# Weight splits moved from GpSimd to ScalarE and VectorE in the state-space part, intra products first, causal mask in the exponent

## What was changed

In the state-space part the splits of units 2 to 54 go from GpSimd to ScalarE (high part) and VectorE (remainder), at fixed places of their programs; GpSimd begins with unit 55. In `chunk_out` the four intra products of a chunk run first, the two products with the old state after them. The causal mask is now 0 or -10000 and enters as the second operand of the minimum that forms the decay's exponent; the product of C-B with the mask, and its buffer, are gone, and decay is multiplied with C-B straight from PSUM. ScalarE's and VectorE's loops over the groups 1 to 6 are written out.

```diff
+U_POOL = U_WOUT + 6
+def ssd_unit(g, j):
+    return U_SSD + 6 * (g + 1) + j
 # GpSimd
-    pool.memset(m.causal[:, :], 1.0).then_inc(S.consts, 1)
+    pool.memset(m.causal[:, :], 0.0).then_inc(S.consts, 1)
-    pool.affine_select(out=m.causal[:, :], in_=m.causal[:, :], compare_op=ALU.is_ge, fill=0.0, base=0,
+    pool.affine_select(out=m.causal[:, :], in_=m.causal[:, :], compare_op=ALU.is_ge, fill=MASKED, base=0,
-    pool.wait_ge(S.w_ready, 2)
-    for u in range(2, 5):
+    pool.wait_ge(S.w_ready, U_POOL)
+    for u in range(U_POOL, U_POOL + 2):
         split_one(u)
-    run(5, (U_FFN0 - 5) // RING)
+    run(U_POOL + 2, (U_FFN0 - U_POOL - 2) // RING)
 # TensorE, chunk_out
-        for j in range(2):
-            for p in range(2):
-                e = 2 * j + p
-                last = mm(yb[p * HD:(p + 1) * HD, j * Q:j * Q + q], m.xdt[0:q, k, e * HD:(e + 1) * HD],
-                          m.dec[0:q, k, e, 0:q], start=True, stop=True)
-            if n > 0:
+        for e in range(HPG):
+            j, p = e // 2, e % 2
+            last = mm(yb[p * HD:(p + 1) * HD, j * Q:j * Q + q], m.xdt[0:q, k, e * HD:(e + 1) * HD],
+                      m.dec[0:q, k, e, 0:q], start=True, stop=True)
+        if n > 0:
+            for j in range(2):
                 last = mm(yb[:, (2 + j) * Q:(2 + j) * Q + q], h[:, j * P:(j + 1) * P], m.act[:, 1, t0:t0 + q],
                           start=True, stop=True)
 # ScalarE
+    def weight_hi(u):
+        act.wait_ge(S.w_hi, u)
+        act.wait_ge(m.w_in[u % RING], 16 * (u // RING + 1))
+        f(m.wh[:, u % RING], m.wraw[:, u % RING], ACT.Copy).then_inc(S.w_hi, 1)
...
         exp_acum(g)
+        weight_hi(ssd_unit(g, 1))
+        weight_hi(ssd_unit(g, 2))
         for n in range(2, 5):
...
             if n == 3 and not first:
                 round_y(g - 1)
+            weight_hi(ssd_unit(g, n + 1))
...
         if more:
+            weight_hi(ssd_unit(g + 1, 0))
             silu_conv(g + 1)
 # VectorE
+    def weight_lo(u):
+        s = u % RING
+        dve.wait_ge(S.w_ready, u)
+        dve.wait_ge(S.w_hi, u + 1)
+        tt(m.wl[:, s], m.wraw[:, s], m.wh[:, s], ALU.subtract).then_inc(S.w_ready, 1)
...
-    conv(0, 0)
-    conv(0, 1)
-    conv(0, 2)
+    for j in range(3):
+        conv(0, j)
+        weight_lo(4 + j)
...
         for e in range(HPG):
-            last = ts(m.dec[0:q, k, e, 0:q], m.acb[0:q, e, t0:t0 + q], m.gac[0:q, ORDER[n], e:e + 1], 0.0,
-                      ALU.subtract, ALU.min)
+            last = stt(m.dec[0:q, k, e, 0:q], m.acb[0:q, e, t0:t0 + q], m.gac[0:q, ORDER[n], e:e + 1],
+                       m.causal[0:q, 0:q], ALU.subtract, ALU.min)
...
-        tt(m.cbm[0:q, k, 0:q], b[0:q, 0:q], m.causal[0:q, 0:q], ALU.mult).then_inc(S.cbm_ready, 1)
...
-        tt(dec, dec, repeat(m.cbm[0:q, k, 0:q], HPG), ALU.mult).then_inc(S.m_ready, 1)
+        tt(dec, dec, repeat(b[0:q, 0:q], HPG), ALU.mult).then_inc(S.m_ready, 1)
...
         before(g, 0)
         before(g, 1)
         if not first:
+            weight_lo(ssd_unit(g, 0))
             window(g)
...
         operands(g, 1)
+        weight_lo(ssd_unit(g, 1))
+        weight_lo(ssd_unit(g, 2))
...
         nxt(0)
+        weight_lo(ssd_unit(g, 3))
...
         operands(g, 4)
+        weight_lo(ssd_unit(g, 4))
         if not first:
             split(g - 1)
+        weight_lo(ssd_unit(g, 5))
         nxt(2)
...
-    with dve.Fori(1, GROUPS - 1) as g:
+    for g in range(1, GROUPS - 1):
         group(g, True)
```

More of the change, by code:

```diff
@@ L29 @@
 EPS = 1e-5
+MASKED = -1e4
 BLK = 128
@@ L137, in __init__ @@
         self.s1_done = sem("s1_done")
-        self.cbm_ready = sem("cbm_ready")
         self.xw_ready = sem("xw_ready")
@@ L303, in __init__ @@
         self.btok = put("btok", [P, 2, NST])
-        self.cbm = put("cbm", [P, 2, Q])
         self.xdt = put("xdt", [P, 2, HPG * HD])
@@ L950, in scalar_program @@
         x_round(k)
+    weight_hi(2)
+    weight_hi(3)
     act.wait_ge(S.pv_in, 16)
@@ L1035, in scalar_program @@
     raw_tile(0, 0, U_SSD)
+    weight_hi(4)
     raw_tile(0, 1, U_SSD + 1)
+    weight_hi(5)
     act.wait_ge(S.dt_dve, DT_STEPS)
@@ L1043, in scalar_program @@
     raw_tile(0, 2, U_SSD + 2)
+    weight_hi(6)
     raw_tile(0, 3, U_SSD + 3)
+    weight_hi(7)
     act.wait_ge(S.consts, 6)
@@ L1085, in scalar_program @@
     group(0, True, first=True)
-    with act.Fori(1, GROUPS - 1) as g:
+    for g in range(1, GROUPS - 1):
         group(g, True)
@@ L1134, in layer_norm_deferred @@
         f(m.rstd[:, :, :], m.msq[:, :, :], ACT.Exp, scale=-0.5).then_inc(S.d_rstd, 1)
[L1136 to L1140, removed]
     def early_bias(k):
@@ L1251, in scalar_program @@
     early_bias(1)
-    v_weight_hi(U_V + 2)
+    weight_hi(U_V + 2)
     normed_tile(2)
-    v_weight_hi(U_V + 3)
+    weight_hi(U_V + 3)
     for k in range(3, 6):
@@ L1330, in vector_program @@
         x_low(k)
+    weight_lo(2)
+    weight_lo(3)
     dve.wait_ge(S.x_lo, KT)
@@ L1437, in vector_program @@
     conv(0, 3)
+    weight_lo(7)
     window(0)
@@ L1445, in before @@
         if n == 0:
+            dve.wait_ge(S.consts, 6)
             dve.wait_ge(S.acb_in, 16 * g + 16)
@@ L1462, in operands @@
         dve.wait_ge(S.s1_done, 5 * g + (n + 1))
-        dve.wait_ge(S.consts, 6)
-        tt(m.cbm[0:q, k, 0:q], b[0:q, 0:q], m.causal[0:q, 0:q], ALU.mult).then_inc(S.cbm_ready, 1)
         cp(m.btok[0:q, k, :], b[0:q, P:2 * P])
@@ L1471, in operands @@
         dve.wait_ge(S.dec_exp, 5 * g + (n + 1))
-        dve.wait_ge(S.cbm_ready, 5 * g + (n + 1))
         dec = m.dec[0:q, k, :, 0:q]
-        tt(dec, dec, repeat(m.cbm[0:q, k, 0:q], HPG), ALU.mult).then_inc(S.m_ready, 1)
+        tt(dec, dec, repeat(b[0:q, 0:q], HPG), ALU.mult).then_inc(S.m_ready, 1)
     def after(g, n):
@@ L1719, in early_gate_second @@
         tt(ta, ta, m.rstd[:, :, :], ALU.mult).then_inc(S.early_t, 1)
[L1721 to L1726, removed]
     def centred_tile(k):
@@ L1885, in vector_program @@
         if k == 4:
-            v_weight_lo(U_V + 2)
+            weight_lo(U_V + 2)
         elif k == 5:
@@ L1889, in vector_program @@
         elif k == 6:
-            v_weight_lo(U_V + 3)
+            weight_lo(U_V + 3)
     normed_lo(KT - 1)
```

## The computation

```python
proj = x @ w_in                       # z, x, B, C, dt; then causal conv + silu on x, B, C
def step(h, inp):                     # one chunk
    xc, dac, bc, cc = inp
    acum = jnp.cumsum(dac, axis=1)
    seg = acum[:, :, None] - acum[:, None, :]
    decay = jnp.exp(jnp.where(causal, seg, -jnp.inf))
    cb = jnp.einsum('btgn,bsgn->btsg', cc, bc)
    y_diag = jnp.einsum('btsg,btsgr,bsgrp->btgrp', cb, decay, xc)
    y_off = jnp.einsum('btgn,bgrpn,btgr->btgrp', cc, h, jnp.exp(acum))
    a_last = acum[:, -1]
    w_in = jnp.exp(a_last[:, None] - acum)
    h_new = h * jnp.exp(a_last)[..., None, None] + jnp.einsum('bsgn,bsgr,bsgrp->bgrpn', bc, w_in, xc)
    return h_new, y_diag + y_off
```

## The kernel as it stood

| | |
|---|---|
| time, median of 3 runs (lowest to highest) | 1716.01 us (1713.54 to 1722.2) |
| the profiled execution: own time, span | 1715.31 us, 1713.6 us |
| busy over the span: PE, DVE, POOL, ACT | 98%, 56%, 52%, 27% |
| granted TensorE clock | 0.997 |
| stretch 160 to 205 us (state-space part), busy of 45 us: PE, DVE, POOL, ACT | 45.00, 42.40, 19.24, 15.96 |
| waits of PE for other engines from 0 to 440 us | 8.1 us (first x tile), 1.4 us (silu of the first group) |
| gate product on DVE (128x1152), mean; split of y on DVE (128x1152), mean | 3022 ns, 1346 ns |

### Profiler output for the unedited kernel

One profiled execution on the slowest core, in us unless ns is written; L12 is line 12 of the kernel. 1 busy time (PEld: TensorE's weight loads), 2 busy tenths in 40 slices (PEclk: granted clock), 3 DMA queues, 4 the chain that ended last, 5 costly groups with the idle time before them and its releaser, 6 DMA issues.

```text
span 1713.6 us, 31874 instructions
## 1 busy us (share of the span) xinstructions
PE 1686.4 (98%) x12252; PEld 1625.2 (95%) x12252; DVE 951.7 (56%) x1664; ACT 467.9 (27%) x816; POOL 897.4 (52%) x736
## 2 busy tenths in 40 slices
PE   8999999999999999999999999999999999999996
PEld 8899999999999999999999888999999999999996
DVE  6999999998846451222315733987255431313226
ACT  3344334444213340211202512111024420302105
POOL 4544444444455655555555265444556555555552
PEclk9999999999999999999999999999999999999998
DMA  5133322233222222222222322222222222222222
GB/s 189 69 105 101 99 94 98 68 99 99 70 77 85 74 85 86 75 85 86 79 81 77 127 85 81 66 68 77 81 80 82 79 86 84 77 86 86 75 86 68
DMA packets 45564, 148.03 MB, mean 86 GB/s; under 512 B 7200, under 2 KB 12704, under 8 KB 44320
## 3 DMA queue, kind: packets, MB, share of 16 engines
q1 hardware_dynamic: 37312, 130.50, 22.9%
q10 hardware_dynamic: 8160, 16.18, 2.9%
HBM read 141.50 MB, written 5.15 MB: 86 GB/s over the span
## 4 chain that ended last, share of the span: by engine, by line
PE 70%; DVE 2%; ACT 1%; issue 0%; ACTq 0%; DVEq 0%
PE ps L596 21%; PE ps L597 21%; PE ps L598 21%; PE ps L845 2%; PE ps L846 2%; PE ps L847 2%; PE ps L899 1%; DVE s L1630 0%; PE ps L900 0%; PE ps L855 0%; PE ps L856 0%; PE ps L901 0%; ACT r L1198 0%; DVE na L1795 0%; DVE vm L1942 0%
## 5 line engine op out<-in xcount | busy, mean ns | idle before, releaser
L596 PE MATMUL ps<-xh,wh 128*128 128x288 f32 (+1 forms) x1968 | 586.9, 298 | 8.1 <-DVE xl L1318 8.1
L518 POOL TENSOR_TENSOR wl<-wraw,wh 128x1024 fp32r<-128x1024 f32 x237 | 582.5, 2458 | 19.8
L598 PE MATMUL ps<-xh,wl 128*128 128x288 f32 (+1 forms) x1968 | 584.0, 297 | 0.0
L597 PE MATMUL ps<-xl,wh 128*128 128x288 f32 (+1 forms) x1968 | 583.9, 297 | 0.0
L596 PE MATMUL ps<-h,wh 128*128 128x288 f32 x1632 | 482.6, 296 | 0.0
L598 PE MATMUL ps<-h,wl 128*128 128x288 f32 x1632 | 480.9, 295 | 0.0
L597 PE MATMUL ps<-h,wh 128*128 128x288 f32 x1632 | 480.5, 294 | 0.0
L515 POOL TENSOR_TENSOR tick<-tick 128x1 f32<-128x1 f32 x237 | 56.0, 236 | 730.3 <-DMA wraw<-wstream 730.3
L596 PEld LDWEIGHTS ps<-xh,wh 128*128 128x128 f32 x1968 | 373.0, 190 | 8.4 <-DVE wl L1321 8.1
L598 PEld LDWEIGHTS ps<-xh,wl 128*128 128x128 f32 x1968 | 372.1, 189 | 0.0
L597 PEld LDWEIGHTS ps<-xl,wh 128*128 128x128 f32 x1968 | 371.8, 189 | 0.2
(11 more groups left out here) (243 smaller groups left out, 1705.2 us busy)
## 6 DMA issues: line engine op xcount, KB each, us to landing
wraw<-wstream SPq DMA_DIRECT2D x241, 512.0 KB, 3.4
acb<-acum_scratch ACTq DMA_DIRECT2D x8, 1152.0 KB, 6.8
out_y<-r SPq DMA_DIRECT2D x8, 288.0 KB, 2.3
xr<-x SPq DMA_DIRECT2D x3, 576.0 KB, 8.5
hs<-ssm_in ACTq DMA_DIRECT2D x8, 128.0 KB, 6.6
out_ssm_s<-hsn ACTq DMA_DIRECT2D x8, 128.0 KB, 5.9
out_ssm_p<-hp ACTq DMA_DIRECT2D x8, 128.0 KB, 1.9
bb<-bias_v ACTq DMA_DIRECT2D x1, 1024.0 KB, 4.9
```

What stands on the lines that cost most here:

```text
L518: pool.tensor_tensor(m.wl[:, s], m.wraw[:, s], m.wh[:, s], ALU.subtract).then_inc(S.w_ready, 1)
L596: mm(out, w_hi, x[0], start=start, stop=False)
L597: mm(out, w_hi, x[1], start=False, stop=False)
L598: return mm(out, w_lo, x[0], start=False, stop=stop)
```

## A guess before measuring

TensorE was taken to bound the kernel where the change acts; the product order's 8 to 11 us, nearly all on the path, gave 1716 - 10 = 1706 us, range 1699 to 1715. The first group might lose or gain about 1 us.

## Measured

Run time went up by 0.56%.

The changed kernel took 1725.62 us (1724.86 to 1727.05), the kernel before 1717.36 us beside it. The ratio is 1.0056, 95% interval 1.0046 to 1.0066: slower by half a per cent, where 1706 us was forecast.

What follows compares the result with a forecast made beforehand.

Steps and rivals of the forecast that it cites:

- TensorE's order: In chunk_out, one switch out and back less saves 0.25 to 0.35 us in each of 32 chunks, 8 to 11 us.
- The two differences that it read: TensorE in chunk_out: L768 before an intra product 0.41 us, otherwise 0.33; second four intra records 0.37 after a switch, otherwise 0.22.
- VectorE gets lighter: Per group, VectorE gains 7.3 us of remainders; decay products return about 4.4, gate some 1.7, first exponents about as much; mask products go.
- The rival that was named: VectorE's products stay slow and it sets the pace: 3 to 4 us in each of 7 groups, about 1728 us; slower 0.07.

## Afterwards

### Why the prediction was wrong

**The main cause.** The change made VectorE wait for ScalarE inside a group. VectorE's program forms the remainders of units 1 and 2 before the output of chunk 0, and ScalarE formed their high parts only behind 6.5 us of root-mean-square, table loads and exponentials. VectorE stood 5.5 us in each of the groups 1 to 7, and everything it did later in the group came later; in the groups 1 to 6 the decay product of the fourth chunk then came 1.5 us after TensorE wanted it. VectorE and ScalarE formed a loop: 16.9 us of ScalarE from the gate product to the two high parts and 35.8 us of VectorE from there to the next gate product, 52.75 us a group, where TensorE alone needs 49.84. With the two high parts moved ahead of the root-mean-square, and nothing else, the kernel took 1707.75 us instead of 1725.62.

**What held: TensorE's order.** The prediction took 8 to 11 us for running the four intra products of a chunk together. The two differences that it read add up to 0.23 us a chunk, and it put 0.25 to 0.35; one chunk fell from 1.48 to 1.14 us, 0.34 us, at the upper end. With the two high parts moved ahead, so that TensorE is not made to wait, a group fell from 51.17 to 49.84 us, 1.33 us for four chunks. The Trainium skill (TensorEngine Tiling (Array Packing), Key Properties) says that a change of the tiling mode drains TensorE; the trace agrees: in one chunk of the kernel before the weight loads stand 0.33, 0.17, 0.12 and 0.17 us at the four changes between full and half width, in one of the kernel after 0.33 and 0.17 us at the two that are left. In the changed kernel the gain could not reach the end: with the old order put back it took 1727.8 us, only 2.2 more, because the groups kept their 52.8 us.

**What held: VectorE gets lighter.** The prediction expected the six remainders a group (7.3 us) to be paid by products that no longer run beside GpSimd. In one group VectorE's busy time went from 48.4 to 45.1 us. The gate product went from a mean of 2923 ns over the eight groups (the table of the profile before has 3022) to 1349 in the first seven, the decay product of a full chunk from 1494 to 677. One row was misread: the decay product of 0.68 us that the prediction took for one without GpSimd ran from 60.32 to 61.00 us, and a subtraction of GpSimd began at 60.50, after it had started. The Trainium skill (GPSIMD Engine Reference, Specifications) says that GpSimd and VectorE contend for SBUF where a VectorE instruction has two SBUF inputs; the trace agrees: with the mask put back, so that the decay product again reads SBUF twice but has no GpSimd beside it, it took 682 ns.

**The step that failed.** "I expect VectorE to end slightly lighter, so that no new wait for m_ready or w_ready comes up." (TensorE waits on these two for VectorE's decay product and for the split of a unit.) The new waits came: 8.9 us in all for the decay product, in six groups, and 1.5 us for remainders. The first half was right and the second does not follow from it. A sum of busy times says whether an engine has time; whether it may use it is decided by what it waits for, in the order of its program. Each remainder is a new wait of VectorE for ScalarE, and where ScalarE's matching instruction stands was in the diff, and ScalarE's 6.5 us between them in the trace before; neither was laid beside the other.

**The rival that was named** was that the products stay slow and VectorE's load sets the pace, 1728 us. Its time was near, its reason wrong: the products became fast, and with the load unchanged and two instructions of ScalarE moved the kernel ran at 1707.75 us. That the rival's time came near was luck.

**What else was missed.** Some 3.6 us were lost between the start of the last group and the end. GpSimd's first subtractions now fall on VectorE's last state decay (2.61 us, 0.42 in the kernel before) and gate (3.20 us, 2.03 in the kernel before, 1.35 with no GpSimd beside it), and TensorE waits 4.0 us for the sum of squares where it waited 1.3; letting GpSimd begin after the gate gave back 2.1 us. A part of these 3.6 us is a stretch at a granted clock of 0.50 (470.4 to 473.8 us); another such stretch (398.7 to 402.1 us) lies in group 6, which took 53.8 us where the groups ahead of it took 52.6 to 52.8. What exactly makes the clock fall stays open: the same wait of 1.5 us left it at 1.00 in the groups 1 to 5, and at the end of the part it stayed at 1.00 after a wait of 2.2 us (GpSimd begun later) and fell after one of 1.9 us (that and the high parts moved ahead).

### What to carry to other kernels

When work moves to another engine, set each new wait beside the place of what it waits for. Here VectorE stood 5.5 us a group at two remainders: one instruction put a few lines too early, or its partner behind a run of table loads, holds up all that follows, however much time the engine has in sum. An engine with little time to spare makes other gains unsafe: the better order of the products alone gave anything from 1704.93 to 1729.18 us while VectorE was 94% busy beside GpSimd, and with GpSimd away from this part and the wait for ScalarE taken out 1706.83 to 1708.73. There VectorE was still 92% busy (41.53 us of the 45 from 160 to 205), so the share of busy time alone does not tell the two apart; the one profiled slip fell on a meeting with GpSimd. Before GpSimd is given elementwise work, see what VectorE does at that moment.

### What the runs showed of the hardware

- One subtraction of GpSimd can stretch a small VectorE instruction far beyond its own length: the decay of the state (128x256, 0.42 us) took 2.61 us beside it, the sum of squares (128x576, 0.75 us) 2.92, four exponents with one tensor input (0.87 us) 3.00. The stretched instruction ends nearly its own length after GpSimd's: the decay of the state 0.28 us after it, the sum of squares 0.61, the last gate product (128x1152, 1.35 us) 1.21. An instruction that reads PSUM and SBUF was not stretched: in the kernel before one (128x256, at 172.85 us) kept its 0.41 us in the middle of a subtraction (172.14 to 174.53).
- ScalarE loaded a table (1.28 us) before the logarithm and again before the exponential that follows it, in every group; the next activation began 0.01 us after the load. The Trainium skill (ScalarE: Activation LUTs, What ACT_TABLE_LOAD costs) gives 1283 ns for the load and 1380 ns of drain beside it; the load agrees, and no row here shows the drain.
